# Gathers of the expert stage as fp32 matmuls, with the group loop unrolled

**Trace summary.** One profiled execution on the slowest core, in us unless ns is written; L12 is line 12 of the kernel. 1 busy time (PEld: TensorE's weight loads), 2 busy tenths in 40 slices (PEclk: granted clock), 3 DMA queues, 4 the chain that ended last, 5 costly groups with the idle time before them and its releaser, 6 DMA issues.

```text
span 587.6 us, 7261 instructions
## 1 busy us (share of the span) xinstructions
PE 559.9 (95%) x2735; PEld 474.9 (81%) x2735; DVE 424.2 (72%) x438; ACT 342.6 (58%) x342; POOL 41.6 (7%) x70
## 2 busy tenths in 40 slices
PE   2999999999999999979999999999999999999991
PEld 2999898888888888878888888888988888888870
DVE  3674659756555566777888868988588986788864
ACT  5544646745434443436777666777477775677742
POOL 6332000000000000421000000000000000000002
PEclk9999999999999999958999999999999999999997
DMA  8986663544456465625999948999769999599201
GB/s 297 347 286 212 214 192 122 189 144 143 144 146 212 160 199 183 255 99 214 323 380 354 367 157 340 366 369 365 265 229 371 352 366 328 201 337 374 91 2 73
DMA packets 34944, 143.50 MB, mean 244 GB/s; under 512 B 2824, under 2 KB 4928, under 8 KB 22496
## 3 DMA queue, kind: packets, MB, share of 16 engines
q1 hardware_dynamic: 33840, 141.30, 67.6%
q0 software_dynamic: 784, 1.76, 1.0%
q10 hardware_dynamic: 288, 0.00, 0.0%
HBM read 142.01 MB, written 1.05 MB: 243 GB/s over the span
## 4 chain that ended last, share of the span: by engine, by line
PE 92%; DVE 2%; ACT 2%; DMA 1%; POOL 1%; issue 0%; SPq 0%; POOLq 0%; DVEq 0%; ACTq 0%
PE ps L1225 80%; PE ps L1501 5%; PE ps L1548 1%; DMA raw<-in_w_in 1%; PE ps L1538 1%; PE ps L1285 1%; PE ps L1307 1%; ACT w_hi L571 1%; PE ps L1398 1%; POOL x2g L547 1%; PE ps L1297 0%; DVE w_lo L807 0%; ACT sq L574 0%; PE ps L1458 0%; ACT x_hi L697 0%
## 5 line engine op out<-in xcount | busy, mean ns | idle before, releaser
L807 DVE TENSOR_TENSOR w_lo<-raw,w_hi 128x2048 fp32r<-128x2048 f32 (+2 forms) x99 | 221.9, 2243 | 80.4 <-ACT w_hi L571 79.5
L571 ACT ACTIVATE w_hi<-raw 128x2048 fp32r<-128x2048 f32 (+2 forms) x99 | 185.5, 1874 | 90.4 <-PE ps L1225 89.2
L1225 PE MATMUL ps<-w_hi,xg_hi 128*128 128x512 f32 x208 | 85.3, 410 | 0.0
L1225 PE MATMUL ps<-w_hi,xg_lo 128*128 128x512 f32 x208 | 83.2, 400 | 0.0
L1225 PE MATMUL ps<-w_lo,xg_hi 128*128 128x512 f32 x208 | 83.1, 399 | 0.0
L1225 PE MATMUL ps<-w_hi,hT_hi 128*128 128x512 f32 (+2 forms) x192 | 75.0, 391 | 0.5 <-DVE hT_lo L842 0.5
L1225 PE MATMUL ps<-w_hi,hT_lo 128*128 128x512 f32 (+2 forms) x192 | 73.7, 384 | 0.0
L1225 PE MATMUL ps<-w_lo,hT_hi 128*128 128x512 f32 (+2 forms) x192 | 73.4, 382 | 0.0
L1225 PEld LDWEIGHTS ps<-w_hi,xg_lo 128*128 128x128 f32 x208 | 39.8, 191 | 9.6
L1225 PEld LDWEIGHTS ps<-w_lo,xg_hi 128*128 128x128 f32 x208 | 39.9, 192 | 8.5
L1225 PEld LDWEIGHTS ps<-w_hi,xg_hi 128*128 128x128 f32 x208 | 40.0, 192 | 8.4
(11 more groups left out here) (275 smaller groups left out, 959.1 us busy)
## 6 DMA issues: line engine op xcount, KB each, us to landing
raw<-in_w_gate_up SPq DMA_DIRECT2D x52, 1024.0 KB, 5.0
raw<-in_w_in SPq DMA_DIRECT2D x22, 1024.0 KB, 5.2
raw<-in_w_down SPq DMA_DIRECT2D x20, 1024.0 KB, 5.1
raw_more<-in_w_gate_up SPq DMA_DIRECT2D x12, 1024.0 KB, 4.9
raw_more<-in_w_down SPq DMA_DIRECT2D x12, 1024.0 KB, 5.1
raw<-in_w_o SPq DMA_DIRECT2D x4, 1024.0 KB, 5.0
raw<-in_w_c_out SPq DMA_DIRECT2D x2, 1024.0 KB, 5.0
raw<-in_w_b_out SPq DMA_DIRECT2D x2, 1024.0 KB, 5.0
```

What stands on the lines that cost most here:

```text
L571: act.activation(dst, src, ACT.Copy).then_inc(hi_ready, 1)
L807: dve.tensor_tensor(dst, src, hi, ALU.subtract).then_inc(lo_ready, 1)
L1225: ins = pe.matmul(dst, a, b, start=first and i == 0, stop=last and i == 2, skip_group_check=True)
```

**Timings so far.**

| what | value |
|---|---|
| median of three runs | 587.3 us |
| span of the profiled execution | 587.6 us |
| TensorE (PE) busy | 559.9 us, 95% |
| VectorE (DVE) busy | 424.2 us, 72% |
| ScalarE (ACT) busy | 342.6 us, 58% |
| GpSimd (POOL) busy | 41.6 us, 7% |
| HBM traffic | 243 GB/s over the span |
| share of PE in the chain that ended last | 92% |

**Reference program.**

```python
h = rmsnorm(x, norm_ffn)                       # x is x1, 256 x 1024
g_p, g_idx = top_k(softmax(t @ w_group_router + b), 1)
e_sel = take_along_axis(e_logits, g_idx)       # the 8 experts of the chosen group
top_p, top_i = top_k(softmax(e_sel), 2)
weights = g_p * (top_p / sum(top_p))
...
for e in range(32):
    gu = t @ w_gate_up[e]                      # 1024 x 512
    y = (silu(gu[:, :256]) * gu[:, 256:]) @ w_down[e]
    out = out + combine[:, e:e + 1] * y
x = x + out
```

**Modification.** x1 times its gain is written as one fp32 copy `xf`, with its columns permuted so that a block's 128 columns lie side by side; the high and low parts are gone. A gather is one fp32 matmul per block and half of the tokens, on an fp32 `sel`. The one-hots of group 0 are made first, and those of the other groups behind the combine weights. `cw` and the transposes of `sel` are fp32 too. The groups are a Python loop, so that `selT` is read in place, and the last scatter stands ahead of the reading of the overflow flag. The three matmuls that cleared the scatter's banks are gone, as is the fourth in group 0: the first scatter starts the sums.

```diff
-        sel = sb("sel", [P, T, SLOTS], F32R)
+        sel = sb("sel", [P, T, SLOTS])
...
-        selT_g = sb("selT_g", [P, SEQ], F32R)
...
-        x_hi = sb("x_hi", [P, T, D], F32R)
-        x_lo = sb("x_lo", [P, T, D], F32R)
+        xf = sb("xf", [P, T, KD, P])
...
-        cw_parts = sb("cw_parts", [P, T, 2, EPG + 1], F32R)
+        cw = sb("cw", [P, T, EPG + 1])
...
-            load_group(0, 0, opening=True)
-            with sp.Fori(1, NG) as g:
+                        sp.wait_ge(lo_ready, m + 1)
+                    sp.dma_start(raw_half(n), src.rearrange("a p n -> (a p) n")).then_inc(raw_landed[raw_slot(n)], 16)
+
+            for g in range(NG):
                 load_group(g * EPG, g)
             sp.wait_ge(ctl_ready, 1)
...
-            pool.memset(y_hi[:].bitcast(F32), 0.0).then_inc(ylo_ready, 1)
-            pool.memset(selT_g[:].bitcast(F32), 0.0).then_inc(selTg_ready, 1)
             for c in range(2):
                 v = slice(BANK * c, BANK * c + BANK)
                 pool.wait_ge(x1_ready, T * c + 2)
-                pool.tensor_tensor(xf[:, 1, v], xs[:, 1, v], g_row[:, v], ALU.mult).then_inc(xf1_ready, 1)
+                pool.tensor_tensor(xf[:, 1, :, P // 2 * c:P // 2 * (c + 1)].rearrange("p k j -> p j k"),
+                                   xs[:, 1, v].rearrange("p (j k) -> p j k", k=KD),
+                                   g_row[:, v].rearrange("p (j k) -> p j k", k=KD), ALU.mult).then_inc(xf1_ready, 1)
             root(4)
-            pool.wait_ge(xhi_ready, 2 * T)
-            for t in range(T):
-                pool.tensor_tensor(x_lo[:, t, BANK:], xf[:, t, BANK:], x_hi[:, t, BANK:], ALU.subtract)\
-                    .then_inc(xlo1_ready, 1)
             pool.wait_ge(xf0_ready, 2)
             pool.wait_ge(xf1_ready, 2)
             pool.dma_start(g_row[:], final_norm.partition_broadcast(P)).then_inc(final_gain_in, 16)
 
 
-            pool.wait_ge(selT_ready, 1)
-            with pool.Fori(0, NG) as g:
-                pool.wait_ge(scattered, g + 1)
-                pool.tensor_copy(selT_g[:], selT[:, bass.ds(g, 1), :].rearrange("p a n -> p (a n)"))\
-                    .then_inc(selTg_ready, 1)
-            pool.wait_ge(ctl_ready, 1)
-            over = pool.value_load(ctl[0:1, 0:1], min_val=0, max_val=1)
-            with pool.If(over > 0):
-                pool.wait_ge(scattered, NG + 1)
-                pool.tensor_copy(selT_g[:], selT[:, NG, :]).then_inc(selTg_ready, 1)
...
-            def x1_hi(c, t):
-                v = slice(BANK * c, BANK * c + BANK)
-                act.wait_ge(xf1_ready if t else xf0_ready, c + 1)
-                act.activation(x_hi[:, t, v], xf[:, t, v], ACT.Copy).then_inc(xhi_ready, 1)
-
-            for t in range(T):
-                x1_hi(0, t)
             for t in range(T):
                 act.wait_ge(x1_ready, T + t + 1)
                 squares(4, t, xs[:, t, :], sq[:, t, :])
-            for t in range(T):
-                x1_hi(1, t)
...
-            def x1_lo(t):
-
-                dve.wait_ge(xhi_ready, t + 1)
-                dve.tensor_tensor(x_lo[:, t, 0:BANK], xf[:, t, 0:BANK], x_hi[:, t, 0:BANK], ALU.subtract)\
-                   .then_inc(xlo0_ready, 1)
-
             def x1_gains(c):
 
                 v = slice(BANK * c, BANK * c + BANK)
                 dve.wait_ge(x1_ready, T * c + 1)
-                dve.tensor_tensor(xf[:, 0, v], xs[:, 0, v], g_row[:, v], ALU.mult).then_inc(xf0_ready, 1)
+                dve.tensor_tensor(xf[:, 0, :, P // 2 * c:P // 2 * (c + 1)].rearrange("p k j -> p j k"),
+                                  xs[:, 0, v].rearrange("p (j k) -> p j k", k=KD),
+                                  g_row[:, v].rearrange("p (j k) -> p j k", k=KD), ALU.mult).then_inc(xf0_ready, 1)
 
             x1_turned(0)
             x1_gains(0)
@@ -1061,8 +1019,6 @@
             x1_gains(1)
             x1_turned(1)
             mean_square(4, D)
-            for t in range(T):
-                x1_lo(t)
             r = refine(4)
...
-            for g in range(NG):
-                for t in range(T):
-                    dve.tensor_scalar(sel[:, t, P * g:P * g + P], slot_f[:], place[:, t, g:g + 1], None, ALU.is_equal)\
-                       .then_inc(sel_ready, 1)
+            for t in range(T):
+                dve.tensor_scalar(sel[:, t, 0:P], slot_f[:], place[:, t, 0:1], None, ALU.is_equal)\
+                   .then_inc(sel0_ready, 1)
             chosen = et[:, 0, :, :]
-            dve.tensor_reduce(chosen, eg[:].rearrange("p t g e -> p t e g"), AX_X, ALU.add)
-            then(dve.tensor_reduce(scal[6], place, AX_X, ALU.max))
-            then(dve.tensor_scalar(scal[12], scal[6], -float(P), None, ALU.add))
-            for t in range(T):
-                dve.tensor_scalar(sel[:, t, P * NG:], slot_f[:], scal[12][:, t, :], None, ALU.is_equal)\
-                   .then_inc(sel_ready, 1)
+            then(dve.tensor_reduce(chosen, eg[:].rearrange("p t g e -> p t e g"), AX_X, ALU.add))
             first, rest, second = et[:, 2, :, :], et[:, 3, :, :], et[:, 4, :, :]
             then(one_hot(first, chosen, scal[2], idx_e, EPG, et[:, 1, :, :], scal[3]))
             then(dve.scalar_tensor_tensor(rest, first, LOWEST, chosen, ALU.mult, ALU.add))
             then(dve.tensor_reduce(scal[4], rest, AX_X, ALU.max))
             dve.tensor_tensor(scal[7], scal[4], scal[2], ALU.subtract).then_inc(d_ready, 1)
+
+            gathered_lo(0, 0)
             then(one_hot(second, rest, scal[4], idx_e, EPG, et[:, 1, :, :], scal[5]))
-
-            gathered_lo(0, 0)
             root_r = r.unsqueeze(2)
             dve.wait_ge(gexp_ready, 1)
             then(dve.tensor_reduce(scal[9], gt[:, 1, :, :], AX_X, ALU.add))
@@ -1127,16 +1077,24 @@
             then(dve.scalar_tensor_tensor(scal[10], scal[8], 1.0, scal[9], ALU.add, ALU.mult))
             then(dve.reciprocal(scal[11], scal[10]))
             then(dve.tensor_tensor(scal[11], scal[11], root_r, ALU.mult))
+            gathered_lo(0, 1)
             then(dve.tensor_tensor(scal[13], scal[11], scal[8], ALU.mult))
             dve.tensor_tensor(et[:, 5, :, :], first, over(scal[11], EPG), ALU.mult)
             dve.tensor_copy(cw[:, :, EPG:], root_r)
             then(dve.tensor_tensor(et[:, 6, :, :], second, over(scal[13], EPG), ALU.mult))
-            then(dve.tensor_tensor(cw[:, :, 0:EPG], et[:, 5, :, :], et[:, 6, :, :], ALU.add), comb_split)
-            dve.wait_ge(comb_hi, 1)
-            dve.tensor_tensor(cw_parts[:, :, 1, :], cw[:], cw_parts[:, :, 0, :], ALU.subtract).then_inc(comb_lo, 1)
+            then(dve.tensor_tensor(cw[:, :, 0:EPG], et[:, 5, :, :], et[:, 6, :, :], ALU.add), cw_ready)
+            for g in range(1, NG):
+                for t in range(T):
+                    dve.tensor_scalar(sel[:, t, P * g:P * g + P], slot_f[:], place[:, t, g:g + 1], None, ALU.is_equal)\
+                       .then_inc(sel_ready, 1)
+            then(dve.tensor_reduce(scal[6], place, AX_X, ALU.max))
+            then(dve.tensor_scalar(scal[12], scal[6], -float(P), None, ALU.add))
+            for t in range(T):
+                dve.tensor_scalar(sel[:, t, P * NG:], slot_f[:], scal[12][:, t, :], None, ALU.is_equal)\
+                   .then_inc(sel_ready, 1)
 
             dve.wait_ge(counted, 1)
-            then(dve.tensor_scalar(cnt[:, 0, :], ps[:, 3, 0:NG], float(P), None, ALU.is_gt))
+            then(dve.tensor_scalar(cnt[:, 0, :], ps[:, 5, 0:NG], float(P), None, ALU.is_gt))
...
-            pe.wait_ge(x1T_ready, 2 * T)
-            pe.wait_ge(ylo_ready, 1)
-            pe.wait_ge(selTg_ready, 1)
-            for b in range(1, 4):
-                pe.matmul(ps[:, 4 + b, :], selT_g[:, 0:P], y_hi[:, 0:BANK], start=True, stop=True)
-
             pe.wait_ge(goh_ready, 1)
             chosen = goh[:].rearrange("p t g -> p (t g)")
             pe.matmul(ps[:, 2, 0:2 * NG], before[:], chosen, start=True, stop=False, skip_group_check=True)
             pe.matmul(ps[:, 2, NG:2 * NG], ones[:], goh[:, 0, :], start=False, stop=True, skip_group_check=True)\
               .then_inc(ranked, 1)
+            pe.wait_ge(x1T_ready, 2 * T)
             for t in range(T):
-                ins = pe.matmul(ps[:, 3, 0:NG], ones[:], goh[:, t, :], start=t == 0, stop=t == 1)
+                ins = pe.matmul(ps[:, 5, 0:NG], ones[:], goh[:, t, :], start=t == 0, stop=t == 1)
             ins.then_inc(counted, 1)
 
             def gather(g, h):
 
                 for k in range(4):
-                    cols = slice(4 * h + k, D, KD)
-                    for i in range(2 * T):
-                        part, t = (x_hi, x_lo)[i // T], i % T
-                        ins = pe.matmul(ps[:, h, P * k:P * k + P], part[:, t, cols],
-                                        sel[:, t, bass.ds(g * P, P)], start=i == 0, stop=i == 2 * T - 1)
+                    for t in range(T):
+                        ins = pe.matmul(ps[:, h, P * k:P * k + P], xf[:, t, 4 * h + k, :], sel[:, t, P * g:P * g + P],
```

(188 more changed lines are left out.)

55 lines of the change are left out of this document (16 added, 39 removed).

**Outcome.** The kernel now needs 2.5% less time.

The changed kernel takes 574.12 us against 587.86 us (medians of four runs each), a ratio of 0.975 (95% interval 0.972 to 0.977).

A forecast was written before the change was run, and what follows sets the result against it. The prediction took TensorE to bound the kernel from the ranking on. It summed 11.4 + 0.6 + 2.1 + 1.3 - 0.8 = 14.6 us, from 587.3 to 572.7, taken as 572.0 us with the clock's chance, between 567.0 and 575.5.

The forecast's parts named there:

- Half as many matmuls make a gather half as long: Six half gathers after the opening: 8 fp32 matmuls replace 16, 3.84 us falls to about 1.9 us each, 11.4 us gained.
- The opening gather gains 0.6 us: First gather, at granted clock 0.50: 7.91 us falls to about 7.3 us, as fp32 passes probably follow the clock.
- chance of one in five: Shorter idle time lets the clock stay at full speed; some 5 us more would go.
- The router's chain gives back 2.1 us: Ahead of the ranking: two small VectorE operations shorten once GpSimd no longer makes the low part of x1; 2.1 us gained.
- The maps cost 0.8 us more: Building the maps in fp32 costs about 0.8 us more.
- The last scatter gains 1.3 us as the flag is read later: End of kernel: the scatter, now ahead of the flag's reading, can begin with the first half of y; 1.3 us gained.
- Unrolling alone moves nothing: Loop over groups: unrolling gains nothing on TensorE, which shows no gap at the loop's edges.

The follow-up runs named there:

- the longer wait for the router: The changed kernel with eight dummy 128x2 copies in VectorE's chain ahead of the group one-hot, about 1.6 us; 575.36 us in one run.

**Why the prediction was right, and where its steps missed.**

**The main cause.** The kernel got faster because the gathers load their stationary operand from columns that lie side by side, no longer from every eighth one. With that layout alone, put into the kernel before with its two-part fp32r gathers and its loop, the time was 575.9 us (ratio 0.978, 0.975 to 0.981), and a group's period fell from 78.35 to 74.39 us; the whole change reached 74.17 us. With the layout undone in the changed kernel the time was 584.2 us, and the period 78.09 us. (The period is the firmer number: total times also carry up to 1.9 us from the start of the mixers, which no edit touches.) The weight load took 337 ns (fp32r) or 335 ns (fp32) with the stride and 192 ns without it in both forms. Three gathers between groups, with some 0.2 us of the last group, make about 12.7 of the 15.1 us between the profiled executions; the layout alone gave 3 x 3.96 = 11.9 us of them. The page "Advanced Engine Details and Errata" of the Trainium skill (section "SBUF Cachelines") says that SBUF is read by lines of 16 bytes and that an access to another line each time costs extra. By that rule a stride of eight fp32 values meets a new line at every element, and the two weight-load times agree with it.

**"Half as many matmuls make a gather half as long": right size, wrong reason.** The prediction put a half gather at 1.9 us and the six at 11.4 us together; a half gather measured 1.70 us, and the three pairs gave about 12.5 us. But each fp32 matmul leaves two weight loads and two matmul records, so 8 of them load weights 16 times, as 16 fp32r matmuls do. The fp32 form and the unrolled loop together gave 0.26 us of a group's period when the stride was kept. That the size came out right is luck in part. The fp32 matmul from which it was priced, in the spatial gating, took 0.24 us with weight loads of 192 ns; the gathers reach that cadence only with their columns side by side, which the prediction did not mention. With the same number of fp32 matmuls and the stride kept, a half gather took 3.72 us. What misled was that one matmul took 0.24 us in both rows: a strided fp32r pass of 0.24 us, and two fp32 passes of 0.12 us each. The kernel before held the hint in its weight loads, 337 ns in the gathers against 192 ns in every costly group of weight loads on its page. It was not used.

**"The opening gather gains 0.6 us": mis-sized.** The prediction took the gather as 7.91 us, to the end of its last record; counted to the next matmul it was 7.71 us. It gained 2.10 us (7.71 to 5.61 us), and the first expert half behind it 2.19 us (5.07 to 2.88 us), because TensorE's clock came back 4.3 us after the gather's start and not after 12.6 us. At a granted clock of 0.50 sixteen fp32 passes took 3.77 us, so without the return all 32 would have taken about 7.5 us (an estimate), near the 7.3 us forecast. The step that failed is the clock, which the prediction had only as a chance of one in five that it would stay at full speed; it fell and came back early. It was right that the old gather did not follow the clock: 0.24 us a matmul at a granted clock of 0.50 and of 1.00. With the columns side by side an fp32r matmul took 0.21 us at 0.50 (6.86 us for 32) and 0.11 us at 1.00 (1.82 us for 16).

**"The router's chain gives back 2.1 us": right.** VectorE's two small operations on the router's chain fell from 1.23 and 1.19 us to 0.16 us each, and the ranking started 2.12 us earlier. In the kernel with the layout alone, where GpSimd still made the low part beside them, they took 1.48 and 1.44 us:

```profile
249.83 3.01 POOL L532 TENSOR_TENSOR x_lo<-xf,x_hi 128x512 fp32r<-128x512 f32 x2 [0.25 <-ACT x_hi L703]
249.90 1.48 DVE L825 TENSOR_TENSOR stat<-stat 128x2 f32<-128x2 f32 x1
251.41 1.44 DVE L826 SCALAR_TENSOR_TENSOR stat<-stat 128x2 f32<-128x2 f32 x1
```

The page "SBUF — State Buffer" of the Trainium skill (section "Who interferes with whom") says that a VectorE instruction with two SBUF inputs contends with GpSimd's reads. These rows agree: each small operation lasted about as long as one of GpSimd's two (3.01 us for both).

**"The maps cost 0.8 us more": the step that missed by most.** The maps are the combine matmuls and the transposes of the one-hots. The prediction priced them and did not follow what they wait for. At full clock they took 2.53 us against 2.18 us before, 0.35 us more, so their price was not the trouble. The one-hots of groups 1 to 3 and of the overflow group now stand behind the combine weights in VectorE's order. TensorE stood still for 1.46 us, and the clock then fell to 0.50 a second time, for 6.8 us. The maps took 4.14 us in place of 2.18 us, and the next expert half began at the lower clock too (3.74 us of it at 0.51). With the one-hots back in their old place and nothing else changed, the kernel took 569.0 us (ratio 0.965, 0.962 to 0.968), 5.1 us under the changed one.

**"The last scatter gains 1.3 us as the flag is read later": near in size, wrong in cause.** The time from the last expert matmul to the addition to x fell by 1.12 us (3.38 to 2.26 us). With the flag read ahead of the scatter again nothing was lost (573.5 us, and 2.27 us for that stretch). With the scatter behind the conditional block 0.56 us came back, in one run. The other 0.56 us was not isolated.

**The sum.** Forecast 14.6 us from 587.3 to 572.7, taken as 572.0 us (a fifth of the 5 us would have made it 571.7); measured 574.12 us, inside the range. Two misses stood against each other, and that is luck: in the opening the clock's early return gave 3.7 us more than was put down, and the wait and the slow stretch behind it took some 4 us more. "Unrolling alone moves nothing" fits, though it was not tried alone: loop and unrolled kernel differ by 0.22 us in a group's period with the same layout, and the fp32 form is in that difference too.

**What to carry to other kernels.**

Look at the weight loads beside the matmuls. At full clock 128 columns side by side took 192 ns here and a stride of eight took 337 ns (at the lower clock the side-by-side loads took up to 333 ns too, so compare at one clock). Where one group's loads are that long, look whether its stationary operand is strided: writing it in the order in which it is read can be worth more than halving the number of matmuls. When work is moved back in an engine's order, ask who waits for it: here 1.5 us of waiting at a place where TensorE had just got its clock back cost 5 us. Before a matmul form is called cheaper, count its passes, not its instructions.

**What the runs showed of the hardware that was not expected.**

The granted clock fell to its lower level (1.2 GHz) around pauses of TensorE of only 1.5 to 1.6 us. In the changed kernel it first fell at 251.7 us, 0.6 us into a pause of 1.59 us, and the second time at 265.3 us, 1.0 us after a pause of 1.46 us had ended, among the small matmuls of the maps. With that second pause taken out there was no second fall. The time at the lower level varied widely: 17.1 us before (251.8 to 268.9 us), 6.8 us both times in the changed kernel, 10.2 us with the longer wait for the router, 17.1 us with the layout alone, where TensorE had waited 4.8 us. In all five kernels with a wait for the router of 1.6 us the first fall lasted 6.8 us, and one of them had the strided layout (250.2 to 257.0 us). So the early return did not hang on the new layout. What sets it is open: a pause of 3.2 us came before both the return 12.6 us after the gather's start (kernel before) and the one after 6.2 us (longer wait).

The stretch between a skipped conditional block and the next matmul held 1.12 us in which TensorE waited for nothing that the profile shows, while reading the flag itself did not show at all. The kernel start varied as well: the same 192 matmuls of the mixers took 26.5 us in some executions and 28.0 to 28.4 us in others.
